# Entering the expert rounds without waiting for their number, choosing routes by ranks, and holding weight loads behind the first row gathers

**Profiler page.** One profiled execution on the slowest core, in us unless ns is written; L12 is line 12 of the kernel. 1 busy time (PEld: TensorE's weight loads), 2 busy tenths in 40 slices (PEclk: granted clock), 3 DMA queues, 4 the chain that ended last, 5 costly groups with the idle time before them and its releaser, 6 DMA issues.

```text
span 1910.8 us, 31521 instructions
## 1 busy us (share of the span) xinstructions
PE 1727.4 (90%) x11555; PEld 1556.7 (81%) x11555; DVE 1254.9 (66%) x1878; ACT 713.8 (37%) x1061; POOL 626.1 (33%) x414
## 2 busy tenths in 40 slices
PE   3999999999999997899679999999999999859990
PEld 1899999888999974677569999998889998647770
DVE  1347775546577746799763777745548785669995
ACT  1333331444200003588653333234430000238873
POOL 2234343423355550111105333433225456111102
PEclk8999999999999998899889999999999999969995
DMA  7427882222356667999753222222216666189984
GB/s 290 99 74 274 293 300 83 75 59 67 111 172 187 189 255 230 356 403 402 290 154 108 61 66 69 59 69 64 60 55 204 177 189 251 65 293 384 402 319 187
DMA packets 268852, 355.67 MB, mean 186 GB/s; under 512 B 45568, under 2 KB 178064, under 8 KB 267696
## 3 DMA queue, kind: packets, MB, share of 16 engines
q1 hardware_dynamic: 239760, 273.58, 43.6%
q10 hardware_dynamic: 21472, 53.04, 7.5%
q0 software_dynamic: 7488, 27.27, 3.8%
HBM read 319.96 MB, written 67.44 MB: 203 GB/s over the span
## 4 chain that ended last, share of the span: by engine, by line
PE 72%; DVE 9%; issue 6%; ACT 4%; DMA 3%; DVEq 3%; POOL 1%; POOLq 1%; ACTq 0%; SPq 0%; PEldq 0%
PE ps L2009 45%; PE ps L2506 7%; PE ps L2097 3%; PE ps L2024 3%; DVE w_lo L1905 2%; DMA raw<-in_w_ada 2%; PE ps L2300 2%; PE ps L2524 2%; PE ps L2287 2%; PE ps L2317 2%; DVE xT_lo L1910 2%; PE ps L2083 1%; ACT w_hi L1271 1%; DVE x L1735 1%; POOL w_lo L860 1%
## 5 line engine op out<-in xcount | busy, mean ns | idle before, releaser
L858 POOL CAST w_hi<-raw 128x1024 fp32r<-128x1024 f32 (+1 forms) x173 | 165.8, 958 | 772.4 <-PE ps L2009 491.9
L2009 PE MATMUL ps<-hT_hi,w_hi 128*128 128x320 f32 x1728 | 401.2, 313 | 4.8 <-POOL w_lo L860 2.8
L2009 PE MATMUL ps<-hT_hi,w_lo 128*128 128x320 f32 x1728 | 393.4, 309 | 0.0
L2009 PE MATMUL ps<-hT_lo,w_hi 128*128 128x320 f32 x1728 | 393.4, 309 | 0.0
L860 POOL TENSOR_TENSOR w_lo<-raw,w_hi 128x1024 fp32r<-128x1024 f32 (+1 forms) x173 | 374.6, 2166 | 25.0 <-issue 0.2
L2009 PEld LDWEIGHTS ps<-hT_hi,w_hi 128*128 128x128 f32 x1728 | 286.7, 188 | 15.3 <-issue 9.5
L2009 PEld LDWEIGHTS ps<-hT_lo,w_hi 128*128 128x128 f32 x1728 | 288.8, 188 | 0.0
L2009 PEld LDWEIGHTS ps<-hT_hi,w_lo 128*128 128x128 f32 x1728 | 288.7, 188 | 0.0
L891 POOL DMA_INDIRECT xg<-h_scratch,sidx x32 | 50.9, 1590 | 353.3 <-PE ps L2497 217.2
L1689 DVE SCALAR_TENSOR_TENSOR ps<-raw,condT,ps 128x512 f32<-128x512 f32 x192 | 135.8, 753 | 8.0
L1205 ACT ACTIVATE sg<-ps 128x640 f32<-128x640 f32 x32 | 22.6, 705 | 309.1 <-PE ps L2009 304.5
(11 more groups left out here) (346 smaller groups left out, 3252.0 us busy)
## 6 DMA issues: line engine op xcount, KB each, us to landing
raw<-in_w_in SPq DMA_DIRECT2D x104, 512.0 KB, 4.2
raw<-in_w_ada SPq DMA_DIRECT2D x90, 512.0 KB, 6.3
expert_scratch<-in_zeros SPq DMA_DIRECT2D x16, 2048.0 KB, 10.7
raw<-in_w_exp_down SPq DMA_DIRECT2D x36, 512.0 KB, 10.9
raw_more<-in_w_exp_gate SPq DMA_DIRECT2D x68, 256.0 KB, 8.0
raw_more<-in_w_exp_up SPq DMA_DIRECT2D x68, 256.0 KB, 9.6
expert_scratch<-yo ACTq DMA_DIRECT2D x32, 512.0 KB, 6.5
raw<-in_w_exp_gate SPq DMA_DIRECT2D x60, 256.0 KB, 8.7
```

What stands on the lines that cost most here:

```text
L858: nc.gpsimd.tensor_copy(hi[:, 0:n], raw[:, slot, 0:n])
L2009: ins = mm(ps[0:m, 2 * b + c, 0:HT], w[:, k * m:(k + 1) * m], act_pair[h][:, chunk0 + k, HT * c:HT * (c + 1)], start=(k == 0 and i == 0), ...
```

**Timings so far.**

| | before |
|---|---|
| median of 3 runs | 1905.53 us (1903.32 to 1907.71) |
| the profiled execution's own time | 1912.66 us |
| its span in the profile | 1910.8 us |
| busy: PE / VectorE (DVE) / ScalarE (ACT) / GpSimd (POOL) | 1727.4 / 1254.9 / 713.8 / 626.1 us |
| chain that ended last, largest shares | PE 72%, DVE 9%, issue 6%, ACT 4%, DMA 3% |

**Task.**

```python
x = x + gt1 * (z @ w_out)
h2 = rms_norm(x, norm2_g) * (1 + sc2) + sh2
x = x + gt2 * hier_moe(h2, w_rg, b_rg, w_re, b_re, w_eg, w_eu, w_ed)

def hier_moe(h, w_rg, b_rg, w_re, b_re, w_eg, w_eu, w_ed):
    t = h.reshape(B * L, D)
    lg = (t @ w_rg).astype(f32) + b_rg.astype(f32)
    grp = jnp.argmax(lg, axis=-1)
    p_grp = jnp.take_along_axis(jax.nn.softmax(lg, axis=-1), grp[:, None], axis=-1)
    le = ((t @ w_re).astype(f32) + b_re.astype(f32)).reshape(-1, N_EXPERT_GROUPS, EXPERTS_PER_GROUP)
    le_sel = jnp.take_along_axis(le, grp[:, None, None], axis=1)[:, 0]
    top_w, top_i = lax.top_k(jax.nn.softmax(le_sel, axis=-1), TOP_K)
    top_w = top_w / jnp.sum(top_w, axis=-1, keepdims=True)
    ...
    hid = jax.nn.silu(jnp.einsum("td,edf->tef", t, w_eg)) * jnp.einsum("td,edf->tef", t, w_eu)
    y = jnp.einsum("tef,efd->td", hid * gate[..., None].astype(hid.dtype), w_ed)
```

**Patch.**

- VectorE compares the logits of a group pairwise and sums the comparisons, so that each expert's rank in its group is known, and chooses by rank. The old route was a maximum, an equality, a priority and a maximum again, once for each of the two experts.
- All engines enter the first round without `info`. The number of rounds is worked out in the first round (`round_info`), and read by each engine at the round's end (`load_count`). The gate weights and the position terms move into `positions`, the two exponentials into ScalarE's prologue.
- SyncE starts a layer's expert weights when the rows are stored and turned. After eight units it waits until the first two row gathers have landed.
- The second norms of tiles 0 and 1 are put behind the mixing of both; ScalarE stores the last row block later in its order, and TensorE does the eight `ada_quad` products earlier.

```diff
@@ SyncE
-                sp.wait_ge(s_info, SET + l + 1)
                 done = rounds_before(sp, l)
-                now = rounds_now(sp, l)
+                now = round_count(sp, l)
...
                         for j, q in in_order(i):
+                            if first and j == 2 * (EXU // 3):
+                                for x_ in range(2):
+                                    sp.wait_ge(r_xg[x_], ((done + r) * (NE // 2) + 1) * 16)
+                                    hold(sp)
                             load(turn, j, e if q < 4 else e - 1, q)
...
+        def load_count(eng, l, g, count):
+
+            eng.wait_ge(s_info, SET + g + 1)
+            hold(eng)
+            eng.reg_load(count, info[0:1, ds(l * 2 + 1, 1)])
+            eng.sem_inc(s_inr, 1)
@@ ScalarE
+                second_root(0)
+                second_root(1)
+                store_h2(0)
+                store_h2(1)
+                for t in range(2, TILES):
+                    second_root(t)
+                    copy_h2(t - 2)
                     if t >= 3:
                         copy_logits(t - 3)
...
+                    if t < PT:
+                        store_h2(t)
+                copy_h2(PT - 1)
                 copy_logits(PT - 2)
+                store_h2(PT)
                 copy_logits(PT - 1)
...
                     def prologue():
                         for q in range(4):
                             half(0, q)
+                        act.wait_ge(s_gx, SET + g + 1)
+                        A(expg[:, :, :], gex[:, :, :], ACT.Exp)
+                        A(exp2[:, :, :], e21[:, :, :], ACT.Exp).then_inc(s_gxe, 1)
@@ VectorE
+                for t in range(TILES):
+                    mix(0, t)
+                mix(1, 0)
+                mix(1, 1)
+                second_norm(0)
+                second_norm(1)
+                for t in range(2, TILES):
+                    mix(1, t)
+                    second_norm(t)
...
+                for i, op in enumerate((ALU.is_gt, ALU.is_ge)):
+                    compared(lgg[:, :, :], gcmp[:, i, :, :], TILES, NG, op)
+                    compared(lge[:, :, :], ecmp[:, i, :, :], TILES * NG, EPG, op)
+                dve.drain()
+                V.copy_predicated(gcmp[:, 0, :, :], lower(TILES), gcmp[:, 1, :, :])
+                V.copy_predicated(ecmp[:, 0, :, :], lower(TILES * NG), ecmp[:, 1, :, :])
+                dve.drain()
+                V.tensor_reduce(grank[:, :, :], in_front(gcmp[:, 0, :, :], NG), AX.X, ALU.add)
+                V.tensor_reduce(erank[:, :, :], in_front(ecmp[:, 0, :, :], EPG), AX.X, ALU.add)
+                dve.drain()
+                V.tensor_scalar(goh[:, :, :], grank[:, :, :], 0.5, None, ALU.is_lt)
...
+                chosen(Em[:, :, :], 1.5).then_inc(s_rM, 1)
+                chosen(E1[:, :, :], 0.5)
...
                     first_slots()
+                    V.tensor_tensor(rtmp[:, :, :], E2[:, :, :], E1[:, :, :], ALU.subtract)
...
+                    V.tensor_reduce(e21[:, :, 0], rtmp[:, :, :], AX.X, ALU.add).then_inc(s_gx, 1)
+                    round_info()
                     V.tensor_tensor(Hm[:, :, :], iota[:, 0:P:16].rearrange("p (o h) -> p o h", o=1).broadcast_to([P, TILES * NE, 8]),
...
@@ TensorE
-                        if l + 1 < DEPTH:
-                            ada_quad(l + 1, 0, t - 3)
+                    if t and l + 1 < DEPTH:
+                        ada_quad(l + 1, 0, t - 1)
...
-                first_quads(3, 6)
+                first_quads(6, KC)
                 pe.wait_ge(s_rM, SET + l + 1)
...
-                first_quads(6, KC)
-                pe.wait_ge(s_info, SET + l + 1)
```

More of the change, by code:

```diff
@@ L152 @@
 _at = 0
-for _name, _n in (("ident", P), ("rot", P), ("iota", P), ("strip", 4 * P), ("fwd", CHUNK),
-                  ("bwd", CHUNK), ("prio", NG), ("base", NE), ("tokid", 2 * TILES), ("cst", 4), ("thr", 4), ("fold", NG + NE)):
+for _name, _n in (("ident", P), ("rot", P), ("iota", P), ("iota1", P), ("strip", 4 * P), ("fwd", CHUNK),
+                  ("bwd", CHUNK), ("base", NE), ("tokid", 2 * TILES), ("cst", 4), ("thr", 4), ("lower", NG * NG), ("fold", NG + NE)):
     CONST[_name] = (_at, _n)
@@ L182, in shape_constants @@
     put("iota", r[None, :])
+    put("iota1", r[None, :] + 1)
     put("block", (r // 8)[:, None] == (np.arange(NE * 16) // 16)[None, :])
@@ L192, in shape_constants @@
     put("bwd", s >= c)
-    put("prio", np.arange(NG, 0, -1)[None, :])
+    put("lower", (np.arange(NG * NG) % NG < np.arange(NG * NG) // NG)[None, :])
     put("base", (np.arange(NE) * SLOTS)[None, :])
@@ L384, in build @@
         gmax = rt("gmax", [P, TILES, 1])
-        geq = rt("geq", [P, TILES, NG])
-        gpk = rt("gpk", [P, TILES, NG])
+        gcmp = at("gcmp", [P, 2, TILES, NG * NG], F32, o_ht + 18944)
+        ecmp = at("ecmp", [P, 2, TILES * NG, EPG * EPG], F32, o_ht + 16384)
+        grank = rt("grank", [P, TILES, NG])
+        erank = rt("erank", [P, TILES * NG, EPG])
+        expg = rt("expg", [P, TILES, NG])
+        exp2 = rt("exp2", [P, TILES, 1])
         goh = rt("goh", [P, TILES, NG])
@@ L390, in build @@
         pgrp = rt("pgrp", [P, TILES, 1])
[L391 to L398, removed]
         e21 = rt("e21", [P, TILES, 1])
@@ L405, in build @@
         rkm = rt("rkm", [P, TILES, NE])
+        rk1 = rt("rk1", [P, TILES, NE])
         rpos = rt("rpos", [P, TILES, NE])
@@ L494, in build @@
         s_gx, s_gxe, s_rM, s_rk, s_info = sem("router_shifted"), sem("router_exps"), sem("routes_ready"), sem("ranks_ready"), sem("rounds_known")
+        s_inr = sem("rounds_read")
         r_oh, r_idx, r_slots = sem("onehot_ready"), sem("slot_step_done"), sem("slots_ready")
@@ L626, in rounds_before, with round_count @@
             return eng.value_load(info[0:1, ds(l * 2, 1)], min_val=1, max_val=5 * DEPTH)
-        def rounds_now(eng, l):
-            return eng.value_load(info[0:1, ds(l * 2 + 1, 1)], min_val=1, max_val=5)
+        def round_count(eng, l):
+            return eng.alloc_register(f"rounds_{l}_{eng.engine.value}")
+        def load_count(eng, l, g, count):
[3 more added lines that the diff above has]
+            eng.sem_inc(s_inr, 1)
         def span(b):
@@ L787, in _ @@
                 hold(sp)
-                with sp.Fori(0, now) as r:
+                with sp.Fori(0, now) as r_:
+                    r = sp.snap(r_, min_val=0, max_val=ROUNDS - 1)
                     g = (done + r) * ROUND_UNITS
@@ L834, in _ @@
                     expert_steps(sp, prologue, step, epilogue)
+                    load_count(sp, l, done + r, now)
             for t in range(TILES):
@@ L871, in _ @@
                     split(l, u)
-                pool.wait_ge(s_info, SET + l + 1)
                 done = rounds_before(pool, l)
-                now = rounds_now(pool, l)
+                now = round_count(pool, l)
                 for i in range(2):
@@ L878, in _ @@
                 hold(pool)
-                with pool.Fori(0, now) as r:
+                with pool.Fori(0, now) as r_:
+                    r = pool.snap(r_, min_val=0, max_val=ROUNDS - 1)
                     g = done + r
@@ L893, in _ @@
                             in_offset=bass.IndirectOffsetOnAxis(ap=sidx[:, e:e + 1].bitcast(U32), axis=0)).then_inc(r_xg[e % 2], 16)
+                    load_count(pool, l, g, now)
                 after = rounds_before(pool, l + 1)
@@ L1236, in copy_logits, with store_h2, second_root @@
                     nc.scalar.copy(lgT[:, t, :], ps[:, 4, 0:P]).then_inc(s_ltc, 1)
-                for t in range(TILES):
+                def store_h2(t):
+                    act.wait_ge(s_h, SET + l * TILES + t + 1)
+                    act.dma_start(h2_d[t * P:(t + 1) * P, :], hbuf[:, t % 2, :]).then_inc(s_h2s[t % 2], 16)
+                def second_root(t):
                     act.wait_ge(s_x1, SET + l * 2 * TILES + TILES + t + 1)
                     root(t, s_sd)
-                    if t >= 2:
-                        copy_h2(t - 2)
+                second_root(0)
[5 more added lines that the diff above has]
+                    copy_h2(t - 2)
                     if t >= 3:
                         copy_logits(t - 3)
[L1245 to L1248, removed]
+                    if t < PT:
+                        store_h2(t)
+                copy_h2(PT - 1)
                 copy_logits(PT - 2)
+                store_h2(PT)
                 copy_logits(PT - 1)
@@ L1253, in _ @@
                 load_mod(gt, 5, s_gtl)
[L1254 to L1257, removed]
                 done = rounds_before(act, l)
-                now = rounds_now(act, l)
+                now = round_count(act, l)
                 hold(act)
                 act.wait_ge(s_clear, SET + 16 * CLEARS)
-                with act.Fori(0, now) as r:
+                with act.Fori(0, now) as r_:
+                    r = act.snap(r_, min_val=0, max_val=ROUNDS - 1)
                     g = done + r
@@ L1327, in _ @@
                     expert_steps(act, prologue, step, epilogue)
```

(138 more changed lines are left out.)

25 lines of the change are left out of this document (removed).

**Forecast.** It took one serial chain from last router logits to first expert product to bound both layers; each first product gains about 8 us, 2 x 8 = 16 us, giving 1889.5 us, range 1882 to 1897.

**After the run.** Faster: a run takes 0.78% less time than it did.

The changed kernel took 1890.84 us (median of 4 runs, 1887.50 to 1894.16) against 1905.87 us (4 runs, 1903.32 to 1907.71): 15.0 us less, a ratio of 0.9922 with a 95% interval of 0.9900 to 0.9944.

What follows compares the result with a forecast made beforehand.

Steps and rivals of the forecast that it cites:

- the rounds behind it carry the gain to the end: After the first expert product, rounds are a balanced pipeline with full DMA engines, so the 16 us shift carries through.
- One chain: Last router logits to first expert product, both layers: one serial chain of routing steps, slot lists, first gather, row turning.
- the early weights: First weight load moves ahead by more than 10 us, so eight units land before the gather.
- The links of the index chain: Logits to indices: three links shorten, so indices come some 7 us earlier per layer.
- Em was to come about 1 us earlier: Logits to Em: ranks instead of two rounds of maxima make Em about 1 us earlier.
- From Em to the one-hot 4 us were to go: Em to one-hot: 6.3 us, mostly round count, weights and loop entry, falls to 2.3.
- The logits were to come about 2 us earlier in each: Ahead of routing: reordered norms and logit copies bring the logits about 2 us earlier per layer.
- The gather: First row gather has the DMA engines nearly to itself and takes about 5 us instead of 7.9.
- VectorE behind the indices: Indices to third low part's end: 11 us instead of 8.7; VectorE, not the gather, releases the rows' low part.
- The case against it: Early loads gain little; pause behind the gathers starves rounds by some 5 us per layer: about 1915 us; slower 0.04.

**Why the prediction was right, and where its steps were not.**

The forecast was 1889.5 us, 16 us less, 8 in each layer; measured were 1890.84 us, 15.0 us less. That the way to the first expert product shortens, and that the rounds behind it carry the gain to the end, held; how the gain divides between the layers and the steps did not, so that a part of the agreement is luck.

**What made the kernel faster.** In each layer the first expert product starts earlier, by 5.7 us in layer 0 and 12.0 us in layer 1 after the first mixing, and the rounds behind it keep their length (167.2 to 166.4 and 168.3 to 167.4 us). The main cause is that nothing ahead of the first product waits for the number of rounds any more, neither the engines nor the loader of the weights, and that VectorE's work on it and on the gate weights stands behind the indices: of the 17.7 us between the two traces, 8.2 lie between Em (the experts chosen for each token) and the one-hot (the first operation of VectorE's slot lists, which give the indices for the gather). Earlier logits give 4.8, the ranks 3.0, the rest 1.7.

With SyncE alone waiting for the count again (and no pause) the kernel took 1903.88 us, ratio 0.9987: 13.0 of the 15.0 us were gone. With the four other engines waiting for it and its work back ahead of the loop it took 1899.20 us, 8.4 more, of which the size is uncertain: its executions spread over 10 us with the granted clock, and at the changed kernel's clock it was some 3 us slower. In its trace, from the slower end, the first products came 2.2 and 6.2 us later, 2.7 us of them through logits that came late in layer 1 at a lower granted clock. The prices don't add up, because two ways meet at the first product, over the indices and over the weights: the later one decides, and each run makes only one late. No run put both waits back together, and none parted the four engines' wait for the number from the work that was moved with it.

**One chain, as predicted, or two.** The forecast named one chain, from the logits over the indices to the gather. That was too little. The way from the first weight's issue to the first product took 15.7 and 17.2 us when it decided; from the one-hot to the first product it took 15.9 and 15.2 us in the changed kernel, so the weights would decide again wherever they start later than about the one-hot. The forecast had the early weights only as a help for the gather. Their early start was necessary because the count now comes behind the indices.

**The links of the index chain.** Em was to come about 1 us earlier: it came 1.5 us nearer to the logits in both layers, and with the old choice put back the first products came 0.9 and 1.6 us later. From Em to the one-hot 4 us were to go: 3.7 and 4.6 went (6.4 to 2.7, 6.3 to 1.8). The indices came 5.3 and 11.2 us earlier where 7 and 7 were said.

**The two layers are not alike.** The logits were to come about 2 us earlier in each. In layer 0 they came 0.4 us later, for TensorE, which got two more modulation products between the tiles, now sets the pace of the tiles (with the old order of these products put back alone the logits came at 44.3 us instead of 47.6), and the ranks then wait for the last modulation weights, a DMA of 7.2 us in the chain. In layer 1 they came 5.2 us earlier: 1.5 up to the last tile's mixing, 3.7 behind it, where the granted clock was 1.00 instead of 0.70 (shares of 2.4 GHz); some 2.7 us of the 3.7 go with the clock, since the same order at 0.80 took 12.50 us there instead of 9.75. With the old order of norms and stores put back the kernel took 1897.18 us, and in layer 1 clock and logits were those of before (0.71, 48.7 us). The right sum, 4 us foreseen and 4.8 found, came from two wrong terms, and that is luck. Why the clock stayed up is not settled: in the kernel before TensorE had stood idle for 3.2 and 1.9 us before it fell, in the kernel after for 2.0 and 0.5 us without a fall; but with the engines put behind the count, and with the old order of modulation products, neither of which touches layer 1's tiles, the idle times were 2.4 and 0.5 us and 2.0 and 0.5 us, and the same stretch had 0.80 and 0.84. The Trainium skill, page "TensorE: Matmul & The Clock Gate", part 1, says that how many products run at the lower level at a kernel's start varies between runs of one kernel. For this stretch there is one trace of each kernel, which can't show it; the granted clock of whole executions does vary, from 0.959 to 0.965 in the ten with the engines behind the count.

**The gather.** Eight units were to have landed before it, and it was to take 5 us. This step failed: it took 7.5 us in layer 0 and at most 7.2 in layer 1, with the DMA engines at 1.05, against 7.9 and 7.7 before. The weights did move ahead, by 8.5 and 16.1 us, but the indices moved as well, so that the lead over the first gather's issue was 8.2 and 8.7 us, too short for 4 MB, which at 393 GB/s take some 10.7 us by estimate, plus what else was in the queues. Where the engines were put behind the count, the indices came later and the lead was 12 us, and layer 0's gathers landed in 4.5 and 5.0 us, as was forecast; in layer 1, with leads of 12.1 and 15.8 us in two traces, they took 4.3 to 6.3 us. The Trainium skill, page "DMA: Bandwidth & Descriptors", section "Queues, rings and completion order", says that a DMA engine takes packets in turn from every queue that has work; a gather that is slowed by loads issued 8 us before it on another queue, 7.5 against 4.5 us, agrees with that.

**VectorE behind the indices.** It was to need 11 us instead of 8.7 to the third low part; it needed 10.7 in layer 1. From the indices to the first product the way shortened by only 0.4 us in layer 0, where the gather still decided, and 0.7 in layer 1. There the chain of waits runs over VectorE and not over the gather, as forecast, but over the slot lists that TensorE takes ahead of the rows, not over the low part, and the gather landed at nearly the same time (7.1 us after its issue); the chain of the kernel after:

```profile
1667.70 1.16 DVE Hm L1899
...
1670.67 0.79 DVE Hq L1905
1671.51 2.32 PE ps L2519 x10
1673.83 1.82 PE ps L2536 x8
...
1678.08 2.36 PE ps L2545 x6
```

**The case against it.** The pause behind the gathers was to starve the rounds in the bad case. It leaves the DMA engines at 0.54 to 0.59 for some 4 us in each layer, but without it the kernel took 1891.72 us, ratio 0.9921: it neither costs nor brings anything that can be measured. In layer 0, from the first product to 800 us, neither ScalarE nor VectorE waits for a weight load in either trace, so the units that it holds back still come in time.

**What to carry to other kernels.**

When a value is needed only at the end of a loop's first pass, enter without it, but look at everyone who waits for it: here the loader's wait alone undid nearly all. Draw both ways to the first product, operands and weights, and price each from its issue. A transfer that is to run in an empty queue needs the earlier ones landed, not issued; if the same change moves both, work out the lead anew.

**What was not expected of the hardware.**

A gather of 128 rows of 4 KB took 4.3 to 6.3 us where the weight loads ahead of it were nearly through, and 7.1 to 8.6 us with the DMA engines full. TensorE's granted clock in one stretch of about 10 to 13 us was 0.70, 0.80, 0.84 or 1.00 from trace to trace, and with one and the same order of work it moved the logits by up to 2.7 us; a part of the gain therefore hangs on it, and may come out smaller in another run.
